# Parameters first on ScalarE's queue, and the constants in two parts

## The chip, the cores and the metric

The kernel runs on one Trainium2 chip as one program on all 8 NeuronCores. No core sends anything to another: each computes the 64 output tokens that it owns, and all it needs of the tokens before them. The metric is the device time in microseconds (us) from start to end of the slowest core.

## What is computed

Two transformer blocks over a sequence of 512 tokens and a width of 1024, in fp32. Only the opening of the first bears on this change: an RMS norm of the input, and then the projection of its result.

```python
def rmsnorm(x, g):
    xf = x.astype(jnp.float32)
    y = xf * lax.rsqrt(jnp.mean(xf * xf, axis=-1, keepdims=True) + EPS)
    return (y * g.astype(jnp.float32)).astype(x.dtype)

def hybrid_mixer(h, positions, ...):
    proj = jnp.einsum("bsd,dc->bsc", h, w_in)        # w_in: 1024 x 2560
    ...                                              # q, k get a rotary embedding by positions
...
h = h + hybrid_mixer(rmsnorm(h, norm_mix_g[l]), positions, ...)
h = h + cross_attention(rmsnorm(h, norm_cross_g[l]), rmsnorm(mem, norm_mem_g[l]), ...)
h = h + conv_ffn(rmsnorm(h, norm_ffn_g[l]), ...)
```

After these come a second block (stick-breaking attention, a gated delta rule, and a mixture of experts whose rows are gathered from HBM) and its output.

## The kernel before, in words

The activations lie transposed: 8 blocks of 128 features by 512 tokens (`xT`, 2 MB). Weights come as tiles of 128 x 1024 fp32 (512 KB), one DMA each, into three buffers `raw`. GpSimd (POOL) splits each tile into a rounded high part `wH` (L1788, one pass) and the rest `wL` (L1793, a second pass that reads `raw` and `wH`), and TensorE multiplies high by high, low by high and high by low (L1816 to L1818), eight blocks to a tile (`one_tile`). `wH` has three buffers, `wL` two, so POOL can be two whole tiles ahead, and the high part of the third.

Each engine has its own program, written out by hand, and semaphores tie them. At the start:

- **SyncE's queue (SP)** issues two pairs of blocks of `xT` (pairs 0 and 2, L1747 and L1748), then all 1445 columns of the constants (`cst`, L1749: identity, ones, the swap matrix of the rotary embedding, masks, frequencies), three weight tiles (L1758), and `memT` (the memory tokens, L1762). Tile 3 waits until POOL has split tile 0.
- **ScalarE's queue (ACT)** issues pairs 1 and 3 of `xT` (L2111, L2112), the parameters `par` (L2113: norm gains, convolution taps), then three small transfers whose semaphore is `few_in`: the lambda vectors, the positions, and `seen`, the mask of the attention (L2114 to L2116).
- **ScalarE** squares the eight blocks as they land (L399, in the order 0 to 7, each pair behind its own semaphore); **VectorE (DVE)** adds the squares up (L407, L410), in the same order.
- **TensorE (PE)** waits for both transfers of `consts_in` (constants and parameters), sums over the partitions with the ones (L1877), and DVE and ACT make the inverse root (L486 to L493). The diagonal `dg` (identity times root, L532) is spread over the partitions by a matmul (L462). For each block DVE multiplies `xT`, gain and root into `tmp` (L554), ACT rounds it to `hH` (L606), and DVE takes the rest as `hL` (L612). With block 0 of both, tile 0 of the weights can begin.
- Behind the norm DVE makes the lambda sums and the rotary angles (L2333 to L2346), for which it waits for all transfers of `few_in` that were issued so far, since one of the constants, `invfreq`, and the positions enter. TensorE sums the squares of `memT` in between (L453).

```python
pe.wait_ge(sems("consts_in"), 32)          # L1869, TensorE, ahead of the first sum
...
eng.wait_ge(sems("consts_in"), 32)         # L2325, DVE
chain(v.tensor_scalar(sc[:, 4:5], PM("subln"), 1.0 - 0.2, None, ALU.mult))
E.wait("both_sums")
norm_dve(E, chain, **NORMS["mix"])
```

Of the kernel before, what the change touches and what calls it, by code (L numbers as in the profile page):

```python
# [32 lines left out]
P = 128  # L33
# [223 lines left out]
def build(nc, a, first=True, second=True):  # L257

    with ExitStack() as ctx:
# [123 lines left out]
        def emptied(E, t):  # L383

            E.eng.wait_ge(sems(f"bank_free{BANK[t]}"), BEFORE_IN_BANK[t] + 1)
# [299 lines left out]
        def second_pe(E, one_tile, rows_tile, turn, h_hi, h_lo):  # L685
# [417 lines left out]
            for n, (p, at, width, to) in enumerate(QUERY_STEPS):  # L1103
                if n == 2:
                    E.after("q_kept0")
                mm = tail_rows(2 + p, ps[to], lambda k: B["h2T"][:, k, :], True, at, width)
                mm.then_inc(stage(f"wq_done{n}"), 1)
                if n == 0:
                    spread_tokens()
                E.after(f"q_kept{n}")  # L1110
                turn_own(ps[TURNED_BANK[n]], B["wqr"][:, p * S + at:p * S + at + width], width // P, f"q_turned{n}")
                E.after(f"q_parts{n}")
                for u in QUERY_UNITS[n]:
                    if u == 0:
                        pe.wait_ge(sems("few_in"), 16 * 5)
                    key_scores(u)
# [289 lines left out]
        def second_dve(E, chain):  # L1406
# [255 lines left out]
            v.tensor_tensor(m, m, y, ALU.add).then_inc(stage("merged"), 1)  # L1662
            E.eng.wait_ge(sems("few_in"), 16 * 7)
            E.after("out2_done")
# [80 lines left out]
        def _(sp):  # L1745
            x_blocks = a["xT"].rearrange("(n k p) t -> n p k t", p=P, k=2)
            sp.dma_start(xT[:, 0:2, :], x_blocks[0]).then_inc(sems("x_in0"), 16)  # L1747
            sp.dma_start(xT[:, 4:6, :], x_blocks[2]).then_inc(sems("x_in2"), 16)  # L1748
            sp.dma_start(cst[:], a["consts"]).then_inc(sems("consts_in"), 16)  # L1749
            def load_tile(t):  # L1750
# [9 lines left out]
            for t in range(N_TILES - LATE_LOADS):  # L1760
                if first and t == RAWS:
                    sp.dma_start(B["memT"][:], a["memT"].rearrange("(k p) t -> p k t", p=P)).then_inc(sems("mem_in"), 16)  # L1762
                load_tile(t)
# [45 lines left out]
        def _(pe):  # L1809
# [61 lines left out]
            if first:  # L1871
# [27 lines left out]
                def exchange(b):  # L1899

                    emptied(E, TILE["in_qk"] + b)
                    if b == 0:
                        emptied(E, TILE["in_u"] + 7)
                    E.at("roped", b - 1)
                    nc.tensor.matmul(ps[3 + b % 2][:, :], C("swap"), B["qkT"][:, b, :], start=True,
# [202 lines left out]
        def _(eng):  # L2108
            E = side(eng, "act")
            x_blocks = a["xT"].rearrange("(n k p) t -> n p k t", p=P, k=2)  # L2110
            eng.dma_start(xT[:, 2:4, :], x_blocks[1]).then_inc(sems("x_in1"), 16)  # L2111
            eng.dma_start(xT[:, 6:8, :], x_blocks[3]).then_inc(sems("x_in3"), 16)  # L2112
            eng.dma_start(par[:], a["params"][:, 0:N_KEPT]).then_inc(sems("consts_in"), 16)  # L2113
            eng.dma_start(B["attT"][:, 1, 0:256], a["params"][:, N_KEPT:N_PARAM]).then_inc(sems("few_in"), 16)  # L2114
# [184 lines left out]
        def _(eng):  # L2299
# [20 lines left out]
            if first:  # L2320
# [9 lines left out]
                lams = B["attT"][:, 1, :]  # L2330
                eng.wait_ge(sems("few_in"), 16 * 3)
                for n in range(2):
                    chain(v.tensor_tensor(lams[:, 256 + 64 * n:320 + 64 * n], lams[:, 128 * n:128 * n + 64], lams[:, 128 * n + 64:128 * n + 128], ALU.mult))  # L2333
                    v.tensor_reduce(sc[:, n:n + 1], lams[:, 256 + 64 * n:320 + 64 * n], AX, ALU.add).then_inc(sems("lam_sums"), 1)
                ang, y = B["att"][:, 0, :], B["att"][:, 1, :]
                eng.wait_ge(sems("few_in"), 16 * 3)
                chain(v.tensor_copy(B["attT"][:, 0, :], B["pos"][:]))
# [86 lines left out]
                def maxima(u):  # L2424
# [4 lines left out]
                    if u == 0:  # L2429
                        eng.wait_ge(sems("few_in"), 16 * 3)  # L2430
                    chain(v.tensor_tensor(z, z, B["seen"][:, SEEN[i]:SEEN[i + 1]].unsqueeze(1).to_broadcast([P, 2, P * (i + 1)]), ALU.add))
# [49 lines left out]
                for u in range(19):  # L2481
# [10 lines left out]
                    if u > 2 and u % TB == 2:  # L2492
                        h = (u - 3) // TB
                        for b in range(2):
                            E.wait("xo_hi")
                            v.tensor_tensor(hL[:, 2 * h + b, :], ps[6 + b][:, :], hH[:, 2 * h + b, :].bitcast(F32),
                                                     ALU.subtract).then_inc(sems("xo_taken"), 1)
                eng.wait_ge(sems("few_in"), 16 * 4)

# [231 lines left out]
```

## Time and profile before

| | |
|---|---|
| median of 3 runs | 1499.51 us (1495.89 to 1500.41) |
| the profiled execution's own time | 1494.59 us |
| its span, on its slowest core, core 5 | 1492.8 us |
| spans of the 8 cores | 1470.3 to 1492.8 us |
| busy share on core 5 | PE 89%, DVE 62%, POOL 47%, ACT 28% |
| first matmul of a weight tile, core 5 | 24.32 us from the span's start |

A view of the profile counts from the first instruction of its core. A row of the timeline gives start, length (both us), engine, line, operation, what is written from what, and in square brackets how long the engine had been idle and what released it. "SPq" and "ACTq" are the issue of a DMA, not its transfer; the DMA views give the time from issue to landing.

### The profile page before, as it was taken

Reading aid. Unit: us, or ns where it says so; the run is one execution under the profiler, and the core shown is the slowest. Engines: PE = TensorE matmul, PEld = TensorE weight load, DVE = VectorE, ACT = ScalarE, POOL = GpSimd, SP = SyncE. Lnnn points to the kernel's source line nnn. Section 1 sums busy time; section 2 is a strip of 40 time slices with the busy share of each in tenths; the row PEclk is TensorE's granted clock in tenths of the full one; section 3 lists DMA queues with packets and bytes.
Section 4 is the critical chain, followed back from the end, with each engine's and each line's share of the span. In section 5 each row is a group of like instructions: output and inputs, shape, how many; then the busy total and the mean of one; then the engine's idle time right before and its main releaser. Section 6 shows DMA issues by size and latency. Waiting matters only on the chain.

```text
span 1492.8 us, 16527 instructions; the slowest of 8 cores (1470.3 to 1492.8 us)
## 1 busy us (share of the span) xinstructions
PE 1322.9 (89%) x6209; PEld 965.9 (65%) x6209; DVE 921.2 (62%) x1396; ACT 421.8 (28%) x918; POOL 700.8 (47%) x430
## 2 busy tenths in 40 slices
PE   4999999999999999999999999999988888545665
PEld 2877777787677888888887877887555862201000
DVE  6899874643579999999215521737853531775343
ACT  3210553223322212121102313452343530233222
POOL 2555436653356777777665535424601310333331
PEclk9999999999999999999999999999989997755555
DMA  6222212321122223222222234212345538599997
GB/s 209 86 93 91 67 62 87 104 85 57 57 71 97 89 98 99 99 99 96 90 96 85 85 114 144 68 56 71 120 130 183 188 113 275 176 344 345 331 345 267
DMA packets 47167, 200.48 MB, mean 134 GB/s; under 512 B 4720, under 2 KB 6000, under 8 KB 38896
## 3 DMA queue, kind: packets, MB, share of 16 engines
q1 hardware_dynamic: 35392, 125.27, 25.3%
q0 software_dynamic: 9216, 67.11, 13.1%
q10 hardware_dynamic: 2480, 7.04, 1.7%
q8 instruction: 49, 0.80, 0.2%
q14 instruction: 30, 0.25, 0.0%
HBM read 199.15 MB, written 0.26 MB: 134 GB/s over the span
## 4 chain that ended last, share of the span: by engine, by line
PE 50%; DVE 22%; DMA 13%; issue 7%; POOL 4%; ACT 3%; DVEq 0%; ACTq 0%; POOLq 0%
DMA sb_ring<-in_experts,sb_expert 11%; PE banks L1816 10%; PE banks L1818 10%; PE banks L1817 10%; DVE sb_sq L2531 7%; DVE sb_tmp L2541 3%; PE banks L724 2%; DVE sb_sq L2529 2%; DMA sb_raw<-in_weights 2%; DVE sb_zL L612 1%; POOL sb_wL L1793 1%; PE banks L1962 1%; PE banks L453 1%; PE banks L934 1%; PE banks L1865 1%
## 5 line engine op out<-in xcount | busy, mean ns | idle before, releaser
L1793 POOL TENSOR_TENSOR sb_wL<-sb_raw,sb_wH 128x1024 fp32r<-128x1024 f32 x159 | 386.6, 2432 | 402.2 <-PE banks L1818 373.9
L1816 PE MATMUL banks<-sb_hH,sb_wH 128*128 128x512 f32 x696 | 279.3, 401 | 7.7 <-DVE sb_hL L612 3.8
L1818 PE MATMUL banks<-sb_hH,sb_wL 128*128 128x512 f32 x696 | 272.8, 392 | 0.0
L1817 PE MATMUL banks<-sb_hL,sb_wH 128*128 128x512 f32 x696 | 272.6, 392 | 0.0
L1788 POOL TENSOR_SCALAR sb_wH<-sb_raw 128x1024 fp32r<-128x1024 f32 x159 | 202.0, 1270 | 53.0 <-DMA sb_raw<-in_weights 53.0
L1123 PE MATMUL banks<-sb_ring,sb_pick 128*64 128x512 f32 x256 | 113.3, 999 | 81.6 <-ACT sb_pick L1358 81.6
L1816 PEld LDWEIGHTS banks<-sb_hH,sb_wH 128*128 128x128 f32 x696 | 131.5, 189 | 42.7 <-POOL sb_wL L1793 5.4
L1804 POOL DMA_INDIRECT sb_ring<-in_experts,sb_expert x64 | 64.1, 1002 | 198.5 <-PE banks L1123 116.1
L1818 PEld LDWEIGHTS banks<-sb_hH,sb_wL 128*128 128x128 f32 x696 | 131.6, 189 | 28.0
L1817 PEld LDWEIGHTS banks<-sb_hL,sb_wH 128*128 128x128 f32 x696 | 131.7, 189 | 27.2 <-issue 1.4
L2531 DVE SCALAR_TENSOR_TENSOR sb_sq<-sb_uab,sb_params,sb_sq 128x512 f32<-128x512 f32 x88 | 145.3, 1652 | 3.1
L1730 DVE SCALAR_TENSOR_TENSOR sb_tmp<-sb_ring,sb_htok 128x1024 f32<-128x1024 f32 x64 | 77.5, 1225 | 91.5 <-DMA sb_ring<-in_experts,sb_expert 91.4
L1123 PEld LDWEIGHTS banks<-sb_ring,sb_pick 128*64 128x64 f32 x256 | 19.3, 195 | 174.4 <-ACT sb_pick L1358 169.3
L2384 DVE SCALAR_TENSOR_TENSOR banks<-sb_cpad,sb_params,banks 128x512 f32<-128x512 f32 x120 | 88.1, 753 | 1.9
L1816 PE MATMUL banks<-sb_zH,sb_wH 128*128 128x512 f32 x176 | 68.7, 390 | 0.4 <-issue 0.3
L1817 PE MATMUL banks<-sb_zL,sb_wH 128*128 128x512 f32 x176 | 68.5, 389 | 0.0
L1818 PE MATMUL banks<-sb_zH,sb_wL 128*128 128x512 f32 x176 | 68.5, 389 | 0.0
L1384 POOL TENSOR_TENSOR sb_tmp<-sb_below,sb_consts 128x512 f32<-128x512 f32 x16 | 20.1, 1269 | 86.3 <-PE banks L934 86.1
L2267 ACT ACTIVATE sb_sq<-sb_sq 128x512 f32<-128x512 f32 x22 | 13.9, 634 | 156.6 <-DVE sb_sq L2531 156.6
L1352 ACT ACTIVATE sb_gelu<-sb_dot 128x1 f32<-128x1 f32 x64 | 13.0, 204 | 120.0 <-DVE sb_tmp L1730 120.0
L2554 DVE TENSOR_TENSOR sb_xT<-sb_xT,banks 128x512 f32<-128x512 f32 x8 | 5.5, 686 | 66.2 <-PE banks L1818 66.2
L2541 DVE TENSOR_TENSOR sb_tmp<-sb_sq 128x512 f32<-128x512 f32 x22 | 41.4, 1882 | 0.0
(464 smaller groups left out, 2451.8 us busy)
## 6 DMA issues: line engine op xcount, KB each, us to landing
sb_raw<-in_weights SPq DMA_DIRECT2D x207, 512.0 KB, 3.2
sb_tA<-in_weights SPq DMA_DIRECT2D x4, 2048.0 KB, 14.2
sb_tB<-in_weights SPq DMA_DIRECT2D x1, 2048.0 KB, 23.8
sb_tB<-in_weights ACTq DMA_DIRECT2D x1, 2048.0 KB, 13.8
sb_tC<-in_weights ACTq DMA_DIRECT2D x1, 2048.0 KB, 25.4
sb_tC<-in_weights SPq DMA_DIRECT2D x1, 2048.0 KB, 13.2
sb_xT<-in_xT SPq DMA_DIRECT2D x2, 512.0 KB, 7.9
sb_xT<-in_xT ACTq DMA_DIRECT2D x2, 512.0 KB, 8.7
```

The costliest lines, as they stand in the source:

```text
L724: mm = pe.matmul(out[f * OWN:f * OWN + OWN, at:at + width], k, w[:, f * S + at:f * S + at + width], start=start, stop=stop, skip_group_che ...
L1123: mm = pe.matmul(ps[6][f * OWN:f * OWN + OWN, :], B["pick"][:, n % 4, :], ring[:, n % RING, D + f * S:D + f * S + S], start=False, stop=(n ...
L1730: v.scalar_tensor_tensor(out=tmp[:, 2 * (n % 2):2 * (n % 2) + 2, :].rearrange("p a t -> p (a t)"), in0=ring[:, n % RING, 0:D], scalar=1.0, ...
L1788: nc.gpsimd.tensor_scalar(wH[:, n % HIS, :], raw[:, t % RAWS, :], 1.0, 0.0, ALU.mult, ALU.add).then_inc(sems("weights_hi"), 1)
L1793: nc.gpsimd.tensor_tensor(wL[:, n % LOS, :], raw[:, t % RAWS, :], wH[:, n % HIS, :].bitcast(F32), ALU.subtract).then_inc(sems("weights_lo" ...
L1804: pool.indirect_dma_start(out=ring[:, n % RING, :], out_offset=None, in_=a["experts"], in_offset=bass.IndirectOffsetOnAxis(ap=B["expert"][ ...
L1816: pe.matmul(out, hi, H, start=start, stop=False)
L1817: pe.matmul(out, hi, L, start=False, stop=False)
L1818: return pe.matmul(out, lo, H, start=False, stop=stop)
L2384: ins = v.scalar_tensor_tensor(out=sum_, in0=x, scalar=w, in1=sum_, op0=ALU.mult, op1=ALU.add)
L2531: ins = v.scalar_tensor_tensor(out=to, in0=u[:, k:S + k], scalar=PM("ffn_w", wcol + k), in1=to, op0=ALU.mult, op1=ALU.add)
L2541: v.tensor_tensor(tmp[:, n % 4, :], sq[:, 2 * s, :], sq[:, 2 * s + 1, :], ALU.mult).then_inc(sems("v_ready"), 1)
```

## The change

The parameters are issued first on ScalarE's queue, ahead of its two pairs of `xT`. Of the constants only the first 256 columns (identity and ones) go out ahead of the weight tiles; the other 1189 go out behind the third tile, ahead of `memT`, and count on `few_in`. So each wait on `few_in` is for one transfer more, and TensorE gets such a wait ahead of its first use of the swap matrix.

```diff
 @block.sync
-            sp.dma_start(cst[:], a["consts"]).then_inc(sems("consts_in"), 16)
+            sp.dma_start(cst[:, 0:2 * P], a["consts"][:, 0:2 * P]).then_inc(sems("consts_in"), 16)
...
             for t in range(N_TILES - LATE_LOADS):
-                if first and t == RAWS:
+                if t == RAWS:
+                    sp.dma_start(cst[:, 2 * P:N_CONST], a["consts"][:, 2 * P:N_CONST]).then_inc(sems("few_in"), 16)
                     sp.dma_start(B["memT"][:], a["memT"].rearrange("(k p) t -> p k t", p=P)).then_inc(sems("mem_in"), 16)
                 load_tile(t)
...
 @block.scalar
+            eng.dma_start(par[:], a["params"][:, 0:N_KEPT]).then_inc(sems("consts_in"), 16)
             eng.dma_start(xT[:, 2:4, :], x_blocks[1]).then_inc(sems("x_in1"), 16)
             eng.dma_start(xT[:, 6:8, :], x_blocks[3]).then_inc(sems("x_in3"), 16)
-            eng.dma_start(par[:], a["params"][:, 0:N_KEPT]).then_inc(sems("consts_in"), 16)
...
 TensorE, in exchange(b), ahead of the first matmul with the swap matrix
                     if b == 0:
                         emptied(E, TILE["in_u"] + 7)
+                        pe.wait_ge(sems("few_in"), 16 * 4)
...
 DVE, ahead of the lambda sums, and again ahead of the angles
-                eng.wait_ge(sems("few_in"), 16 * 3)
+                eng.wait_ge(sems("few_in"), 16 * 4)
...
 (the four later waits on few_in likewise: 3 to 4, 4 to 5, 5 to 6, 7 to 8)
```

SyncE's queue from the kernel's start, before:

```order
L1747 DMA sb_xT<-in_xT 128x2x512
L1748 DMA sb_xT<-in_xT 128x2x512
L1749 DMA sb_consts<-in_consts 128x1445
L1758 DMA sb_raw<-in_weights 128x1024 x3
L1762 DMA sb_memT<-in_memT 128x8x256
L1758 DMA sb_raw<-in_weights 128x1024 [waits weights_lo] x135
```

and with the change (its lines from there on are numbered one higher):

```order
L1747 DMA sb_xT<-in_xT 128x2x512
L1748 DMA sb_xT<-in_xT 128x2x512
L1749 DMA sb_consts<-in_consts 128x256
L1758 DMA sb_raw<-in_weights 128x1024 x3
L1762 DMA sb_consts<-in_consts 128x1189
L1763 DMA sb_memT<-in_memT 128x8x256
L1758 DMA sb_raw<-in_weights 128x1024 [waits weights_lo] x135
```

The three weight tiles now follow 256 columns of constants in place of 1445, and `memT` follows the same columns as before.

ScalarE's queue and its first work, before:

```order
L2111 DMA sb_xT<-in_xT 128x2x512
L2112 DMA sb_xT<-in_xT 128x2x512
L2113 DMA sb_params<-in_params 128x440
L2114 DMA sb_attT<-in_params 128x256
L2115 DMA sb_pos<-in_pos 128x512
L2116 DMA sb_seen<-in_seen 128x1280
L2127 ACT_TABLE_LOAD
L399 ACTIVATE sb_sq<-sb_xT 128x512 [waits x_in0] x2
L399 ACTIVATE sb_sq<-sb_xT 128x512 [waits x_in1] x2
L399 ACTIVATE sb_sq<-sb_xT 128x512 [waits sq_used,x_in2] x2
L399 ACTIVATE sb_sq<-sb_xT 128x512 [waits sq_used,x_in3] x2
```

and with the change:

```order
L2113 DMA sb_params<-in_params 128x440
L2114 DMA sb_xT<-in_xT 128x2x512
L2115 DMA sb_xT<-in_xT 128x2x512
L2116 DMA sb_attT<-in_params 128x256
L2117 DMA sb_pos<-in_pos 128x512
L2118 DMA sb_seen<-in_seen 128x1280
L2129 ACT_TABLE_LOAD
```

The parameters have passed two pairs of `xT`; what ScalarE computes, and in what order, is as it was.

## Rows read from the trace of the kernel before

**Rows 1.** Spans and granted TensorE clock of the cores (the slowest, and the fastest)
```profile
core 0: 1470.3 us, clock 0.929
...
core 5: 1492.8 us, clock 0.916
```
**Rows 2.** Stretches of core 5: length, PE, PEld, DVE, ACT, POOL, clock, DMA, GB/s
```profile
0.00:24.30 24.30, 3.94 (x10) 2.30 (x11) 9.98 (x20) 7.21 (x12) 7.64 (x9) 1.00 0.89 255
...
46.70:100.00 53.30, 53.24 (x235) 43.15 (x235) 50.05 (x78) 9.56 (x17) 32.01 (x18) 1.00 0.27 89
```
**Rows 3.** The chain of waits from the start, core 5: start, length, what
```profile
1.80 13.04 DMA sb_params<-in_params
...
35.29 2.78 DVE sb_att L2345
...
39.54 0.70 DVE sb_att L2345
```
**Rows 4.** DMAs by issue, core 5: size of one, us from issue to landing
```profile
sb_xT<-in_xT SPq DMA_DIRECT2D x1, 512.0 KB, 9.4
sb_xT<-in_xT ACTq DMA_DIRECT2D x1, 512.0 KB, 10.7
sb_consts<-in_consts SPq DMA_DIRECT2D x1, 722.5 KB, 11.6
sb_params<-in_params ACTq DMA_DIRECT2D x1, 220.0 KB, 13.0
sb_raw<-in_weights SPq DMA_DIRECT2D x1, 512.0 KB, 14.4
...
sb_seen<-in_seen ACTq DMA_DIRECT2D x1, 640.0 KB, 20.8
...
sb_memT<-in_memT SPq DMA_DIRECT2D x1, 1024.0 KB, 24.2
```
**Rows 5.** Timeline, core 5: the squares, their adds and the wait behind them
```profile
10.71 2.44 ACT L399 ACTIVATE sb_sq<-sb_xT 128x512 f32<-128x512 f32 x4 [1.42 <-DMA sb_xT<-in_xT]
11.37 3.08 DVE L410 TENSOR_TENSOR sb_dg<-sb_dg,sb_sq 128x512 f32<-128x512 f32 x4 [0.71 <-ACT sb_sq L399]
14.87 0.15 DVE L2326 TENSOR_SCALAR sb_sc<-sb_params 128x1 f32<-128x1 f32 x1 [0.42 <-DMA sb_params<-in_params]
```
**Rows 6.** The same wait on core 4, and the last pair of squares on core 3
```profile
16.84 0.15 DVE L2326 TENSOR_SCALAR sb_sc<-sb_params 128x1 f32<-128x1 f32 x1 [1.82 <-DMA sb_params<-in_params]
...
12.45 1.15 ACT L399 ACTIVATE sb_sq<-sb_xT 128x512 f32<-128x512 f32 x2 [0.80 <-DMA sb_xT<-in_xT]
13.11 1.49 DVE L410 TENSOR_TENSOR sb_dg<-sb_dg,sb_sq 128x512 f32<-128x512 f32 x2 [0.46 <-ACT sb_sq L399]
```
**Rows 7.** Timeline, core 5: POOL's splits beside DVE's low parts, and the first matmul
```profile
16.70 1.04 POOL L1788 TENSOR_SCALAR sb_wH<-sb_raw 128x1024 fp32r<-128x1024 f32 x1 [16.24 <-DMA sb_raw<-in_weights]
...
21.27 2.36 POOL L1793 TENSOR_TENSOR sb_wL<-sb_raw,sb_wH 128x1024 fp32r<-128x1024 f32 x1
22.60 1.57 DVE L612 TENSOR_TENSOR sb_hL<-sb_tmp,sb_hH 128x512 fp32r<-128x512 f32 x1
23.58 1.50 POOL L1788 TENSOR_SCALAR sb_wH<-sb_raw 128x1024 fp32r<-128x1024 f32 x1
24.32 0.77 PE L1816 MATMUL banks<-sb_hH,sb_wH 128*128 128x512 f32 x1 [3.20 <-DVE sb_hL L612]
24.75 0.86 DVE L612 TENSOR_TENSOR sb_hL<-sb_tmp,sb_hH 128x512 fp32r<-128x512 f32 x1
26.19 0.68 DVE L612 TENSOR_TENSOR sb_hL<-sb_tmp,sb_hH 128x512 fp32r<-128x512 f32 x1
```
**Rows 8.** Timeline, core 5: first uses of the memory tokens, of few_in, and TensorE's last wait
```profile
31.88 1.32 ACT L399 ACTIVATE sb_sq<-sb_memT 128x256 f32<-128x256 f32 x4
32.62 0.22 DVE L2333 TENSOR_TENSOR sb_attT<-sb_attT 128x64 f32<-128x64 f32 x1
...
45.67 1.05 PE L453 MATMUL banks<-sb_consts,sb_sq 128*128 128x1 f32 x8 [0.25 <-ACT sb_sq L399]
```

More of the change, by code:

```diff
@@ L1114, in second_pe @@
                     if u == 0:
-                        pe.wait_ge(sems("few_in"), 16 * 5)
+                        pe.wait_ge(sems("few_in"), 16 * 6)
                     key_scores(u)
@@ L1662, in second_dve @@
             v.tensor_tensor(m, m, y, ALU.add).then_inc(stage("merged"), 1)
-            E.eng.wait_ge(sems("few_in"), 16 * 7)
+            E.eng.wait_ge(sems("few_in"), 16 * 8)
             E.after("out2_done")
@@ L2335, in _ @@
                 ang, y = B["att"][:, 0, :], B["att"][:, 1, :]
-                eng.wait_ge(sems("few_in"), 16 * 3)
+                eng.wait_ge(sems("few_in"), 16 * 4)
                 chain(v.tensor_copy(B["attT"][:, 0, :], B["pos"][:]))
@@ L2429, in maxima @@
                     if u == 0:
-                        eng.wait_ge(sems("few_in"), 16 * 3)
+                        eng.wait_ge(sems("few_in"), 16 * 4)
                     chain(v.tensor_tensor(z, z, B["seen"][:, SEEN[i]:SEEN[i + 1]].unsqueeze(1).to_broadcast([P, 2, P * (i + 1)]), ALU.add))
@@ L2497, in _ @@
                                                      ALU.subtract).then_inc(sems("xo_taken"), 1)
-                eng.wait_ge(sems("few_in"), 16 * 4)
+                eng.wait_ge(sems("few_in"), 16 * 5)
                 add_tiles("co", gained=("norm_ffn", B["fH"], B["fL"]), kept=B["keep"][:])
```

## The prediction

> **What bounds the kernel now.** I read the cores first, then the busy time by stretches, then the chain of waits from the start, and then, instruction by instruction, the first 46 us. Core 5 is the slowest [rows 1]. From 46.70 us to 100 us TensorE is busy 53.24 of 53.30 us [rows 2], so there a later or an earlier start is handed on unchanged; before that, in the first 24.30 us, it is busy for 3.94 us only. The change touches nothing but that opening, so at most some of 24 us of 1492.8 is at stake, and all of it lies on the path.
>
> What holds the opening is read from the chain of waits: 13.04 us of it are the transfer of the parameters, up to 14.84 us [rows 3], and TensorE's sum waits for the same semaphore as DVE's row at 14.87 us, which follows at once [rows 5]. That looks like a big target, but the row beside it tells what is next. DVE adds up the squares until 11.37 + 3.08 = 14.45 us, and is then idle for only 0.42 us before the parameters are there [rows 5]. The reader should see that the 13 us are not on offer, only the 0.42. On core 4 the same wait is 1.82 us [rows 6]. The second thing that holds the start is less plain. The first matmul of a weight tile (24.32 us) waits for DVE's first `hL`. That row took 1.57 us, while the same operation takes 0.68 us at 26.19; between 22.60 and 23.63 POOL ran its subtraction L1793. The second `hL` took 0.86 us beside POOL's L1788 [rows 7]. So POOL's work on tiles 1 and 2 costs the norm 0.89 + 0.18 = 1.07 us. The weights themselves are no wait: tile 0 is split well before its first matmul.
>
> Landings on core 5, issue plus time to landing [rows 4]: `xT` pair 2 at 10.64 (issued 1.24), pair 3 at 12.0 (issued 1.30), constants at 13.35 (1.75), parameters at 14.8 (1.80), tile 0 at 16.64 (2.24), `seen` at 24.4 (3.56), `memT` at 28.2 (3.98).
>
> **The change part by part.**
>
> *Parameters first.* They no longer hold the sum: gain up to 0.42 us. But their 220 KB now go ahead of pairs 1 and 3 on the same queue. Pair 3 was already just in time: the four squares at 10.71 took 2.44 us where four of 0.61 at the pace of the other groups take 2.19, and DVE's adds behind them had some 0.26 us to spare (square 6 ends at about 12.65, its add starts at 11.37 + 2 x 0.77 = 12.91) [rows 5]. How far pair 3 slips no row shows, so I bound it. Lower end 0: the second queue has 594 KB less in front of its tiles, and pair 3 could be served as fast as before. Upper end 2.8 us: that is what the parameters took behind pair 3 (12.0 to 14.8), beside the long rows of the constants. At the 255 GB/s of the whole core in this stretch [rows 2] 220 KB are 0.86 us, if both queues share the delay; at half of that, if ScalarE's queue bears it alone, 1.7 us. I take 1.3 us, between these two, well under the upper end because the long rows of the constants are gone. Then pair 3 lands at 13.3. From the start of the last two squares to the end of the adds core 3 took 13.11 + 1.49 - 12.45 = 2.15 us [rows 6], so the sum can start at 13.3 + 2.15 = 15.45 in place of 14.87: +0.58 us. The break-even slip is 14.87 - 2.15 - 12.0 = 0.72 us. The Trainium skill, DMA: Bandwidth & Descriptors, section "Issuing engines are not separate DMA queues", says that DMAs issued by ScalarE and SyncE run on the same 16 engines and interleave, so that a second queue saves only issue time; with its limit of 358 GB/s to a core, 220 KB would be an estimated 0.6 us, under the break-even, and the start a gain of about 0.1 us. The trace agrees that both queues are served at once, but pair 3 landed 1.4 us behind pair 2, issued 0.06 us apart, so the shares are not even.
>
> *Constants cut to identity and ones.* 594 KB leave SyncE's queue ahead of tile 0. Nothing computes on them before DVE's angles at 33.85. Tile 0 landed 16.64 - 13.35 = 3.29 us behind the constants and pair 2 at 10.64; with 128 KB of constants (about 0.5 us at the 2.71 us for 722 KB) it lands near 10.64 + 0.5 + 2.8 = 13.9 us, some 2.5 us earlier. POOL's two splits of 1.04 + 2.36 us and their gaps (3.43 a tile, 16.70 to 20.13) then end near 13.9 + 6.9 = 20.8 us, in place of 23.63. The first `hL`, at 22.60 + 0.58 = 23.2, no longer meets a subtraction, nor (with L1788 of tile 2 done near 22) a first pass: **-1.07 us**. What POOL newly meets are DVE's last adds, which read two tensors in SBUF too: L1788 from 13.9 to 15.0 beside two adds of 0.69. Bounds: 0, and the 0.89 us of a full meeting with L1793 for each of two adds, 1.8 us. L1788 cost a DVE row 0.18 [rows 7], and it is the nearest: **+0.2 us**. The Trainium skill, SBUF — State Buffer, section "Who interferes with whom", says that a DVE instruction with two inputs in SBUF and a GpSimd one that reads SBUF exclude each other, and the later one waits until the other is done. The row agrees nearly: `hL` started at 22.60 and ended 0.54 us after POOL's instruction. By that rule the add would stand still up to a whole L1788, 1.04 us, and the sum would come out 0.8 us later than mine.
>
> *The rest of the constants, and the waits.* They go out behind tile 2, and `memT` has the same bytes ahead of it, so it stays near 28.2; its squares start at 31.88 [rows 8]: hidden by 3.7 us. `few_in` was complete with `seen` at 24.4, and the constants' rest lands before `memT`; DVE asks at 32.62 [rows 8], so the raised wait is free with 4 us of cover, and would cost only what it lands beyond that. Behind it stand the angles and then ScalarE's sigmoid, on which TensorE waits last, 0.25 us at 45.67 [rows 8]. TensorE's new wait, ahead of the swap matrix, comes after ten weight tiles, later than 100 us: nothing. The later waits count one more of a transfer long landed. One more DMA issue on SyncE's queue, 0.5 us, ahead of `memT`: covered the same way.
>
> *Sum*, core 5: +0.58 (sum starts later) - 1.07 (meeting with POOL gone) + 0.2 (meeting with the adds) = **-0.3 us**. DVE, ACT, POOL and TensorE keep their distances behind the first matmul (DVE's 2.78 us row at 35.29 [rows 3] is a meeting with L1793 that is started by the end of tile 0, and moves with it), so the end moves by the same. Against the profiled execution: 1494.6 - 0.3 = 1494.3. That execution lies 4.9 us below the median of the three runs, so I forecast for the median 1499.5 - 0.3 = **1499.2 us**.
>
> **The rivals.**
>
> *Both gains arrive.* Pair 3 slips by less than 0.72 us, the adds end at 14.45, and the sum is -0.42 - 1.07 = -1.5 us: 1498.0. For it: the queue of SyncE is relieved, and core 4's wait of 1.82 us shows that elsewhere more is to be had. Against it: pair 3 is late already. With core 4's wait, at most -2.9 us.
>
> *The parameters only change places with the input, and POOL falls on the adds.* If pair 3 slips the full 2.8 us it lands at 14.8, the adds end at 16.95, and the last two meet POOL's L1793 of tile 0 (15.1 to 17.4): up to 1.8 us. The sum starts at 18.7, +3.9 us; with the -1.07 it is +2.8: 1502.3. If in addition the shift lets DVE's angles meet L1793 once more (2.78 in place of 0.70 us [rows 3], 2.1 more, and TensorE's wait of 0.25 us behind them longer by it), it is +4.9: 1504.4, slower. It decides from a slip of 2 us on, with tile 0 landing before 14.5. Against it: before, that slip of 2.8 us ran beside rows of 5780 bytes, which are no longer there.
>
> *The change does nothing that the end sees.* The opening's gain is on the chain, but the slowest core is set elsewhere: spans differ by 22.5 us, with granted clocks of 0.929 and 0.916 [rows 1]. Then 1499.5, whatever the first 25 us do.
>
> **How the numbers follow.** My forecast has 0.5, both gains 0.25, nothing at the end 0.13, the bad meeting 0.12, of which a third passes +4.5 us. A measurement of this kernel can tell 0.3%, 4.5 us, from no change; the three runs alone lie that far apart. All cases but the tail of one are inside that. What is left for the outer classes is mostly the scatter of a median, whose single runs reached 1495.9 and 1494.6. So faster 0.08, same 0.87, slower 0.05. The range: the cases span -2.9 to +4.9, and with the scatter of -3.6 to +0.9 around the median seen before, 8 in 10 lie from 1494.5 to 1502.5.
>
> **What would show it.** In the profile after: parameters landing near 5 us; pair 3 near 13.3; DVE's adds ending near 15.5, and the sum at once behind them, no longer behind a DMA; POOL's first split near 14 us; the first `hL` at 0.7 us; the first weight matmul within 1 us of 24.0; `memT` and the rest of the constants landed before 29. Wrong would be: pair 3 below 12.7 (second case), an add that takes over 1.5 us (third), a DVE wait on `few_in`, or a median outside 1495 to 1504.

## The result, and the profile after

The changed kernel took 1503.95 us (median of 15 runs) against 1500.41 us of the kernel before, run beside it: a ratio of 1.0025, with a 95% interval of 1.0015 to 1.0036. That is some 3.8 us slower, and 1503.95 lies above the forecast range (1494.5 to 1502.5). It is less than the 0.3% by which the prediction told slower from the same, but its interval leaves no change out. (The three runs that the prediction had, and the longer set, agree: 1499.5 and 1500.4.) The two medians take in executions of a slower state with a lower granted clock; the ratio is formed from the fast executions alone.

The profiled execution took 1500.81 us, with a span of 1499.0 us on core 7. Six of the eight cores have a longer span than before. The medians of the two dies went from 1487.6 to 1493.8 and from 1488.4 to 1496.1 us, the first at a granted clock of 0.922 before and 0.919 after, the second at 0.919 both times:

```profile
core 5: 1498.1 us, clock 0.915
...
core 7: 1499.0 us, clock 0.920
die 0 (median of its cores): 1493.8 us, clock 0.919
die 1 (median of its cores): 1496.1 us, clock 0.919
```

The chain of waits of the changed kernel, core 7, up to the first sum on TensorE (start, length, what). It answers to [rows 3]:

```profile
1.24 11.00 DMA sb_xT<-in_xT
12.26 0.64 ACT sb_sq L399
12.93 0.70 DVE sb_dg L410
...
15.31 1.35 DVE sb_dg L410
...
16.75 2.65 DVE sb_dg L410
...
19.50 1.35 DVE sb_dg L410
20.85 0.14 issue
20.98 1.85 PE banks L1878 x8
```

The parameters have left the chain. In their place stands a pair of `xT`, and behind it six adds of squares, of which three take 1.35, 2.65 and 1.35 us in place of 0.70.

Which pair it is, the DMA view by issue tells (core 7, us from issue to landing; it answers to [rows 4]):

```profile
sb_xT<-in_xT SPq DMA_DIRECT2D x1, 512.0 KB, 7.8
sb_params<-in_params ACTq DMA_DIRECT2D x1, 220.0 KB, 6.4
...
sb_xT<-in_xT ACTq DMA_DIRECT2D x1, 512.0 KB, 11.0
...
sb_xT<-in_xT SPq DMA_DIRECT2D x1, 512.0 KB, 9.6
...
sb_xT<-in_xT ACTq DMA_DIRECT2D x1, 512.0 KB, 14.1
sb_raw<-in_weights SPq DMA_DIRECT2D x1, 512.0 KB, 12.6
```

With the issues at 0.75, 0.76, 1.24, 1.25, 1.75 and 2.25 us these are landings at 8.6 (pair 0), 7.2 (parameters), 12.2 (pair 1), 10.8 (pair 2), 15.8 (pair 3) and 14.8 (tile 0). Both pairs of ScalarE's queue are late, and tile 0, issued half a microsecond after pair 3, lands a microsecond ahead of it.

The timeline of core 7 shows what tile 0 did there (it answers to [rows 5] and [rows 7]):

```profile
12.26 2.19 ACT L399 ACTIVATE sb_sq<-sb_xT 128x512 f32<-128x512 f32 x4 [2.53 <-DMA sb_xT<-in_xT]
12.93 7.91 DVE L410 TENSOR_TENSOR sb_dg<-sb_dg,sb_sq 128x512 f32<-128x512 f32 x6 [2.37 <-ACT sb_sq L399]
14.95 1.17 POOL L1789 TENSOR_SCALAR sb_wH<-sb_raw 128x1024 fp32r<-128x1024 f32 x1 [14.49 <-DMA sb_raw<-in_weights]
15.89 1.15 ACT L399 ACTIVATE sb_sq<-sb_xT 128x512 f32<-128x512 f32 x2 [1.44 <-DMA sb_xT<-in_xT]
16.20 2.65 POOL L1794 TENSOR_TENSOR sb_wL<-sb_raw,sb_wH 128x1024 fp32r<-128x1024 f32 x1
18.82 1.49 POOL L1789 TENSOR_SCALAR sb_wH<-sb_raw 128x1024 fp32r<-128x1024 f32 x1
...
28.65 0.69 DVE L612 TENSOR_TENSOR sb_hL<-sb_tmp,sb_hH 128x512 fp32r<-128x512 f32 x1
29.49 0.77 PE L1817 MATMUL banks<-sb_hH,sb_wH 128*128 128x512 f32 x1 [2.32 <-DVE sb_hL L612]
```

Set the three long adds beside POOL's rows. The one at 15.31 ends at 16.66, and POOL's L1789 had ended at 16.12. The one at 16.75 ends at 19.40; L1794 had ended at 18.85. The one at 19.50 ends at 20.85; L1789 had ended at 20.31. Each add ends 0.54 or 0.55 us after the instruction of POOL that was running when it started. In [rows 7] it is the same: 22.60 + 1.57 = 24.17, and L1793 ended at 23.63; 24.75 + 0.86 = 25.61, and L1788 ended at 25.08. So an add that reads two tensors in SBUF does not lose a share; it waits for the end of POOL's instruction. The first `hL` at 28.65, which met nothing, took 0.69 us. The same holds on all eight cores of all 14 kernels that were profiled for this document: in their openings 202 adds or low parts started while POOL was splitting a tile, and 197 of them ended 0.53 to 0.56 us after POOL's instruction. The other five had started within its last 0.06 us; two of these waited for POOL's next instruction as well.

The core with the longest span changes from run to run, so what follows is compared by the median of the eight cores, each read from its own timeline (us from the span's start):

| | before | after |
|---|---|---|
| pair 0, pair 1 of `xT` landed | 7.5, 7.9 | 7.2, 11.5 |
| pair 2, pair 3 landed | 11.2, 12.4 | 10.0, 15.8 |
| parameters, tile 0 landed | 15.6, 16.8 | 6.8, 14.4 |
| the seven adds ended | 14.96 | 20.34 |
| six adds L410, length of their rows together | 4.57 | 7.36 |
| first sum on TensorE | 15.66 | 20.49 |
| first weight matmul | 24.53 | 29.00 |
| first weight load for a matmul with the swap matrix | 90.6 | 94.9 |
| last weight load for a score matmul of the mixer | 209.7 | 213.8 |
| first expert matmul (L1123) | 1291.5 | 1296.5 |

The opening is 4.5 us longer, and it is handed on: 4.3 us at the swap matrix, 4.1 at the end of the scores, 5.0 at the experts. No later loss is needed to explain the measured 3.8 us.

### The profile page after: what moved, and what is told of

It reads as the page before. It is cut to its first block, busy times and chain, and to the rows that moved or that the text cites. A ratio compares the mean times of both kernels' runs of the same rounds, so it can differ in the third digit from the quotient of the medians.

```text
span 1499.0 us, 16528 instructions; the slowest of 8 cores (1485.9 to 1499.0 us)
## 1 busy us (share of the span) xinstructions
PE 1317.4 (88%) x6209; PEld 961.5 (64%) x6209; DVE 923.7 (62%) x1396; ACT 421.1 (28%) x918; POOL 701.8 (47%) x430
## 2 busy tenths in 40 slices
DMA packets 47311, 200.48 MB, mean 134 GB/s; under 512 B 4736, under 2 KB 6144, under 8 KB 39040
## 4 chain that ended last, share of the span: by engine, by line
PE 45%; DVE 28%; DMA 13%; issue 8%; POOL 3%; ACT 3%; DVEq 0%; ACTq 0%; POOLq 0%
DMA sb_ring<-in_experts,sb_expert 11%; PE banks L1817 9%; PE banks L1819 9%; PE banks L1818 8%; DVE sb_sq L2533 7%; DVE banks L2386 3%; DVE sb_tmp L2543 3%; PE banks L724 2%; DVE sb_sq L2531 2%; DMA sb_raw<-in_weights 2%; DVE sb_zL L612 1%; POOL sb_wL L1794 1%; PE banks L1964 1%; PE banks L453 1%; PE banks L1123 1%
## 5 line engine op out<-in xcount | busy, mean ns | idle before, releaser
L1794 POOL TENSOR_TENSOR sb_wL<-sb_raw,sb_wH 128x1024 fp32r<-128x1024 f32 x159 | 387.2, 2435 | 406.6 <-PE banks L1819 376.8
L1789 POOL TENSOR_SCALAR sb_wH<-sb_raw 128x1024 fp32r<-128x1024 f32 x159 | 202.2, 1272 | 54.1 <-DMA sb_raw<-in_weights 54.1
L1123 PE MATMUL banks<-sb_ring,sb_pick 128*64 128x512 f32 x256 | 114.5, 1008 | 84.4 <-ACT sb_pick L1358 84.4
L1123 PEld LDWEIGHTS banks<-sb_ring,sb_pick 128*64 128x64 f32 x256 | 19.3, 197 | 178.6 <-ACT sb_pick L1358 172.8
L2269 ACT ACTIVATE sb_sq<-sb_sq 128x512 f32<-128x512 f32 x22 | 13.9, 632 | 156.6 <-DVE sb_sq L2533 156.6
## 6 DMA issues: line engine op xcount, KB each, us to landing
sb_tB<-in_weights ACTq DMA_DIRECT2D x1, 2048.0 KB, 14.5
sb_tC<-in_weights SPq DMA_DIRECT2D x1, 2048.0 KB, 14.8
```

Source lines behind the costliest of these rows:

```text
L1123: mm = pe.matmul(ps[6][f * OWN:f * OWN + OWN, :], B["pick"][:, n % 4, :], ring[:, n % RING, D + f * S:D + f * S + S], start=False, stop=(n ...
L1789: nc.gpsimd.tensor_scalar(wH[:, n % HIS, :], raw[:, t % RAWS, :], 1.0, 0.0, ALU.mult, ALU.add).then_inc(sems("weights_hi"), 1)
L1794: nc.gpsimd.tensor_tensor(wL[:, n % LOS, :], raw[:, t % RAWS, :], wH[:, n % HIS, :].bitcast(F32), ALU.subtract).then_inc(sems("weights_lo" ...
```

## The experiments

Two things were open. Why was pair 3 late by more than the upper end of what I had allowed, and pair 1 too; and how is the loss split between the late input, the meeting with POOL, and the two halves of the change? "Last squares" below is where the last group of ScalarE's squares starts, "adds end" and "first matmul" are as in the table, all medians of eight cores. Ratios are to the kernel before, run on the same chip.

**1. The split of the constants alone.**

```diff
-            eng.dma_start(par[:], a["params"][:, 0:N_KEPT]).then_inc(sems("consts_in"), 16)
             eng.dma_start(xT[:, 2:4, :], x_blocks[1]).then_inc(sems("x_in1"), 16)
             eng.dma_start(xT[:, 6:8, :], x_blocks[3]).then_inc(sems("x_in3"), 16)
+            eng.dma_start(par[:], a["params"][:, 0:N_KEPT]).then_inc(sems("consts_in"), 16)
```

> The split of the constants alone; the parameters stay behind both pairs of xT on ScalarE's queue. Theory (the parameters ahead of xT make pair 3 late, and late adds then meet POOL's early splits): pair 3 is squared at about 11.7 us again (median of the cores; 15.90 in the changed kernel, 11.67 before), the adds end near 15.1, the sum starts near 15.2 (15.66 before), POOL's first split near 14.5, the first weight matmul near 24.0 (24.53 before, 29.00 changed), time 0 to 0.1% under before. Rival (the early weight tiles are what makes pair 3 late, whoever stands ahead of it): last squares at 14 us or later, first weight matmul at 26.5 or later, 0.15% over before.

Measured: last squares 11.24 (the last group holds four squares on most cores; the first of pair 3 starts at 12.25), pairs 1 and 3 landed at 7.9 and 11.7, adds end 14.77, sum 15.12, tile 0 at 15.7, first matmul 23.83; ratio 0.9993 (0.9982 to 1.0004). The rival falls: with the short constants in front, the tiles harm nothing while pair 3 is on time. By itself this half makes the opening 0.7 us shorter, so it does not cause the loss by itself. POOL's first split came at 15.74 us, not near 14.5 as expected: tile 0 is as early as 14.4 only when the parameters go first too.

**2. The parameters first alone.** The constants are whole on SyncE's queue as before, and the counts of `few_in` are as before; the parameters moved. (TensorE keeps the change's wait on `few_in` ahead of the swap matrix, for three transfers; all three had landed some 70 us before it.)

> The parameters first on ScalarE's queue, the constants whole as before. Theory that both halves of the change are needed for the whole loss: pair 3 lands later by the place it gave up, last squares near 15 us (11.67 before), adds end near 17.1, but POOL's subtraction comes only near 18 us, so the adds stay near 4.6 to 4.8 us busy (7.36 changed); first weight matmul near 26 us, +1.5 to +2 on before, time +0.1%. Rival, that the parameters' place alone makes the loss: first weight matmul at 28.5 or later, +0.25%.

Measured: pairs 1 and 3 landed at 12.0 and 17.3, tile 0 at 16.3, adds end 21.84, six adds busy 6.84 us, first matmul 30.49; ratio 1.0041 (1.0028 to 1.0053). My expectation missed, and the rival held: this half alone makes the whole loss, and more (6.0 us at the first weight matmul). Even with the long transfer of the constants in the other queue, tile 0 overtakes pair 3, and POOL meets the adds. The DMA view by issue, core 7:

```profile
sb_xT<-in_xT ACTq DMA_DIRECT2D x1, 512.0 KB, 11.6
...
sb_consts<-in_consts SPq DMA_DIRECT2D x1, 722.5 KB, 12.7
sb_xT<-in_xT ACTq DMA_DIRECT2D x1, 512.0 KB, 16.2
sb_raw<-in_weights SPq DMA_DIRECT2D x1, 512.0 KB, 14.7
```

Pair 3, issued at 1.75 us together with the constants, lands at 17.9; the constants' 722 KB at 14.4 and tile 0 behind them at 16.9.

**3. POOL held until the adds are done.** The changed kernel, with

```diff
+            pool.wait_ge(sems("sq_used"), KB)
             for n, t in enumerate(PARTED):
```

> The changed kernel, with POOL's first split held until DVE's last add of squares is done. Theory (the meeting of the adds with POOL is 2.8 us of the loss): adds busy 4.6 us (7.36 changed), sum near 18.1, first weight matmul near 26.5 to 27.0 (29.00 changed), time 0.15% under the changed one, so about +0.1% on before. Rival (the slip of pair 3 is the whole loss, the adds would be late anyhow): first weight matmul still at 28.5 or later.

Measured: pair 3 at 15.5, adds end 17.66, six adds busy 4.57, first matmul 26.36; ratio 1.0006 (0.9997 to 1.0015). The transfers are those of the changed kernel, so the difference of 2.6 us in the first matmul is the price of the meeting, but for some 0.3 us by which pair 3 landed earlier in this profile. The timeline, core 5 (POOL now waits for the last add):

```profile
14.98 1.15 ACT L399 ACTIVATE sb_sq<-sb_xT 128x512 f32<-128x512 f32 x2 [2.69 <-DMA sb_xT<-in_xT]
15.64 1.49 DVE L410 TENSOR_TENSOR sb_dg<-sb_dg,sb_sq 128x512 f32<-128x512 f32 x2 [1.80 <-ACT sb_sq L399]
17.22 1.04 POOL L1790 TENSOR_SCALAR sb_wH<-sb_raw 128x1024 fp32r<-128x1024 f32 x1 [16.77 <-DVE sb_dg L410]
```

From the start of the last two squares to the end of the adds it is 15.64 + 1.49 - 14.98 = 2.15 us, the number that the prediction took from [rows 6].

**4. Tile rows viewed as two halves.** In the changed kernel the first three tiles' transfers were written as `p (a m) -> p a m` with a = 2.

> The changed kernel, with the first three weight tiles loaded in rows of 2048 bytes in place of 4096, the same bytes in the same order. Theory (the two queues take turns row by row or packet by packet, so the queue with the longer rows gets more of the bytes, and tile 0 runs over pair 3): last squares 0.8 to 1.5 us earlier (15.0 or less, 15.90 changed), POOL's first split 0.5 to 1.5 us later (14.53 changed), first weight matmul 1 to 2.5 us earlier. Rival (both queues share the bytes evenly, whatever the rows): last squares within 0.3 us of 15.90.

The page of the profile counts 47311 packets with the edit and 47311 without: the two halves of a row lie side by side, and the transfer was the same. So it tells nothing of rows. It is a second copy of the changed kernel: pair 3 at 15.1, first matmul 28.41, ratio 1.0022 (1.0010 to 1.0034). Against 15.8 and 29.00 it shows what one profile scatters by, some 0.6 to 0.8 us.

**5. The tiles held until pair 3 has landed.**

```diff
+            sp.wait_ge(sems("x_in3"), 16)
             for t in range(N_TILES - LATE_LOADS):
```

> The changed kernel, with SyncE's queue holding the weight tiles back until pair 3 of xT has landed. Theory (pair 3 is late because the tiles behind the short constants overtake it in the other queue): pair 3 lands at 13.0 to 13.8 us (median of the cores; 15.8 changed, 12.4 before), the adds end near 15.5 and are 4.6 us busy, the sum starts near 15.7; tile 0 lands near 17.5, its splits meet the first low parts, and the first weight matmul is at 24.5 to 25.5 (29.00 changed). Rival (ScalarE's queue is slow by itself, whatever runs beside it): pair 3 at 15 us or later, first weight matmul after 26.5.

Measured: pair 3 at 12.8 (15.8 changed), 1.6 us behind pair 1 at 11.2, adds busy 4.67, first matmul 25.84; ratio 1.0014 (1.0002 to 1.0027). ScalarE's queue is not slow by itself: pair 3 lands 1.6 us behind pair 1 when no tile is beside it, and 4.3 us behind it with the tiles. But the adds end at 16.61, not at 15.5 as expected, the first weight matmul lies just outside the expected 24.5 to 25.5, and with pair 3 at 12.8 the adds can't be waiting for it. What they follow is pair 1: from its squares (11.2 + 0.65) six adds of 0.77 us in a row make 16.5. On core 5 squares and adds run through without a stop, though pair 3 is there at 12.2, where the tiles' issue follows it:

```profile
10.59 3.23 ACT L399 ACTIVATE sb_sq<-sb_xT 128x512 f32<-128x512 f32 x6 [3.35 <-DMA sb_xT<-in_xT]
11.25 4.67 DVE L410 TENSOR_TENSOR sb_dg<-sb_dg,sb_sq 128x512 f32<-128x512 f32 x6 [3.19 <-ACT sb_sq L399]
12.22 1.46 SPq L1758 DMA_DIRECT2D sb_raw<-in_weights  x3
```

**6. Short rows.** The changed kernel with tile 0 in four transfers of 256 columns, in rows of 1024 bytes (POOL waits for all four):

```diff
+                if t < 1:
+                    for q in range(3):
+                        sp.dma_start(raw[:, t, 256 * q:256 * q + 256], W[t][:, 256 * q:256 * q + 256]).then_inc(sems(f"piece{t}"), 16)
+                    sp.dma_start(raw[:, t, 768:D], W[t][:, 768:D]).then_inc(sems(f"raw_in{t}"), 16)
+                    return
```

> The changed kernel, with tile 0 loaded in four pieces of 256 columns, so in rows of 1024 bytes in place of 4096. Theory (the queues take turns by rows or groups of rows, so long rows win bytes): pair 3 lands at 14.5 us or earlier (15.1 to 15.8 in three kernels with the same transfers) and tile 0 lands behind it, where it landed 1.0 to 1.4 us ahead. Rival (bytes are shared whatever the rows): pair 3 within 15.1 to 15.8 and tile 0 still ahead of it, or pair 3 unchanged and tile 0 later only by its three more issues, 1.5 us.

Measured: 47743 packets, so this edit did reach the queue; pair 3 at 13.6, POOL's first split at 18.73, adds busy 4.67 and ended at 16.62, first matmul 25.89; ratio 1.0016 (1.0004 to 1.0028). The same bytes in rows of a quarter let pair 3 through 1.5 to 2.2 us earlier, and the order of pair 3 and tile 0 turns round. The edit also adds three issues on SyncE's queue (some 0.5 to 0.8 us each), and these can't be told apart from the rows in tile 0's own delay. But on cores 5 and 7 all four pieces were issued by 5 us, and the first of them landed only at 12.1 and 11.6 us, so work stood in that queue all the time.

**7 and 8. The parameters off the sum's wait.** Both are the split alone, the parameters with a semaphore of their own:

```diff
-            pe.wait_ge(sems("consts_in"), 32)
+            pe.wait_ge(sems("consts_in"), 16)
...
-                eng.wait_ge(sems("consts_in"), 32)
+                eng.wait_ge(sems("consts_in"), 16)
+                E.wait("both_sums")
+                root_dve(E, chain, 1, KB, 1.0 / D)
+                diagonal(E, 0)
+                eng.wait_ge(sems("par_in"), 16)
+                spread_out(E, 0, KB, lambda g, k: xT[:, k, :], lambda g, k: PM("norm_mix", k), S, HS, None, "h_ready", [])
                 chain(v.tensor_scalar(sc[:, 4:5], PM("subln"), 1.0 - 0.2, None, ALU.mult))
-                E.wait("both_sums")
-                norm_dve(E, chain, **NORMS["mix"])
```

in 7 with the parameters third on ScalarE's queue,

> The split of the constants alone (parameters third on ScalarE's queue, as before), and the parameters with a semaphore of their own: TensorE's first sum waits for identity and ones only, DVE for the parameters only ahead of its first multiplication by the gain. Theory: no core's sum waits for the parameters (core 1 with the split alone: sum 1.70 us behind its adds), sum 0.15 us behind the adds on all cores, first weight matmul near 23.6 (23.83 with the split alone, 24.53 before), time 0.05 to 0.1% under before. Rival (nothing left to gain, or the earlier start meets POOL more): first weight matmul 24 or later, time as before.

in 8 behind identity and ones on SyncE's.

> As the one with the parameters' own semaphore, but the parameters issued on SyncE's queue, behind identity and ones and ahead of the tiles. Theory: both queues have 1024 KB of xT first, so pair 3 lands near 12 us as before; the parameters near 13.5, tile 0 some 0.8 us later than with the split alone (15.7), which keeps POOL off the adds; first weight matmul 23.5 to 24.2, time 0 to 0.1% under before. Rival (any 220 KB early cost the input): pair 3 after 13 us, first weight matmul 25 or later.

Measured, 7: the sum 0.15 us behind the adds on all cores, as expected, first matmul 23.76; ratio 1.0006 (0.9992 to 1.0021). 8: pair 3 at 11.8, parameters at 13.8, tile 0 at 16.9, sum 14.84, but the first `hL` took 1.58 us and the first matmul was at 24.19; ratio 1.0010 (1.0000 to 1.0021). The openings are 0.8 and 0.3 us shorter than before, and the time doesn't show it: both ratios lie above 1, that of 8 with its interval just touching 1.0000, which a shorter opening doesn't explain. Against 7, a tile that comes two microseconds later gives back part of the gain in 8, since POOL's subtraction then meets the first `hL` for longer.

**9. Pair 2 ahead of pair 1.** Experiment 5, with ScalarE squaring (and so DVE adding) the pairs in the order 0, 2, 1, 3.

> The kernel with the tiles held back until pair 3 has landed, and the pairs of xT squared and added in the order 0, 2, 1, 3 in place of 0, 1, 2, 3. Theory (with POOL and the tiles out of the way, what is left of the loss is pair 1, which lands at 11.2 us behind pair 2 at 10.4, with six adds of 0.77 us in a row behind it): the adds of pair 2 run while pair 1 is under way, the adds end 0.6 to 1.1 us earlier (15.5 to 16.0, 16.61 with the held tiles alone) and the sum with them. Rival (pair 3 or the adds' own pace sets the end): adds end within 0.3 us of 16.61.

Measured: pairs 2, 1, 3 at 10.5, 11.5, 13.6; adds end 16.00 (16.61 in experiment 5), sum 16.14. That is the lower edge of what was expected, with pair 3 itself 0.8 us later here; it speaks for pair 1 as what held experiment 5, but not by much more than a profile scatters. The first matmul was at 26.51, later than in 5, as the first `hL` took 2.35 us beside POOL. Ratio 0.9998 (0.9979 to 1.0017).

**10. Another small transfer ahead.** The kernel before, with the 128 KB of lambda vectors (rows of 1024 bytes) ahead of pair 1 in place of the 220 KB:

```diff
+            eng.dma_start(B["attT"][:, 1, 0:256], a["params"][:, N_KEPT:N_PARAM]).then_inc(sems("few_in"), 16)
             eng.dma_start(xT[:, 2:4, :], x_blocks[1]).then_inc(sems("x_in1"), 16)
```

> The kernel before, with only the 128 KB of lambda vectors (rows of 1024 bytes) issued ahead of pair 1 on ScalarE's queue, in place of the parameters' 220 KB. Theory A (the queues take turns, so what counts is that a transfer stands ahead of pair 1, not its bytes): pair 1 lands at 10.3 us or later (7.9 before, 11.2 to 11.5 with the parameters first). Theory B (the slip goes by the bytes ahead): pair 1 slips by 128/220 of what it did, or by 128 KB at ScalarE's queue's pace of about 114 KB/us: at 9.0 to 9.9 us. By either the first weight matmul is later than before (24.53), at 26.5 or later, and the time 0.1% or more over before.

Measured: pairs 0, 2 at 6.1, 9.8; pairs 1, 3 at 11.6 and 16.8; adds end 21.16, first matmul 29.81. Pair 1 is nearly as late with 128 KB ahead of it as with 220 KB (12.0 in experiment 2, the same kernel otherwise; 11.5 in the changed one), and so is pair 3 (16.8 against 17.3). The bytes ahead count for 0.5 us at most: theory A. The profile's opening is 5.3 us longer, and still 5.1 us at the swap matrix and 5.2 at the experts, while the measured ratio is only 1.0007 (0.9986 to 1.0027). That interval leaves the 0.35% out; the set was small and its runs of the kernel before scattered, and I have no other reason for it.

**11. Identity and ones first on SyncE's queue,** with the split alone.

> The split of the constants alone (parameters behind both pairs on ScalarE's queue), with identity and ones, 128 KB, issued first on SyncE's queue, ahead of pairs 0 and 2. Theory (the two queues are served in turns, transfer beside transfer, whichever queue and whatever source; a small one ahead shifts the pairs of its queue one turn back): pair 0 lands at 10 us or later (7.4 with the split alone), behind pair 1, and pair 2 at 14 us or later (11.0); the adds end at 17 or later, first weight matmul 26.5 or later. Rival (only ScalarE's queue, or only reads from the parameters' tensor, are slow; or bytes alone count): pair 0 at 8 to 8.5 us, pair 2 at 11.5 to 12, first weight matmul within 1 us of 23.83.

Measured: pairs 1, 3 at 6.0, 10.9; pairs 0, 2 at 8.8, 12.8; adds end 17.30, first matmul 25.95 (+2.1 on the split alone); ratio 1.0014 (0.9988 to 1.0039). Pair 0 and the first weight matmul lie outside both expectations; only the adds' end fits the theory. The other queue's pairs come forward by 1.9 and 0.8 us, and the queue with the small transfer in front falls behind, as with ScalarE's; but by 1.4 and 1.8 us, where 10 cost ScalarE's 3.7 and 4.4. So it isn't peculiar to one queue or one source tensor, and it isn't symmetric.

**12. One small transfer ahead on both queues.** The changed kernel, with identity and ones first on SyncE's queue as well.

> The changed kernel, with identity and ones first on SyncE's queue too, so that both queues have one small transfer ahead of their two pairs. Theory (turns): the pairs are beside each other again, pairs 0 and 1 land within 1 us of each other at 8.3 to 9.5 us, pairs 2 and 3 at 12 to 13.5 (changed: 7.2, 11.5, 10.0, 15.8), which is the 348 KB ahead at 280 KB/us; the adds end at 15.5 to 16.5 and the first weight matmul is at 24.5 to 26 (29.00 changed). Rival (anything ahead on ScalarE's queue costs it 3 to 4 us): pair 1 at 11 us or later again.

Measured: pairs 0, 1 at 8.6, 9.7; pairs 2, 3 at 12.1, 13.3; tile 0 at 14.6; adds end 16.30, first matmul 25.06; ratio 1.0001 (0.9988 to 1.0014). With the parameters still first on their queue, pair 1 lands 1.8 us earlier and pair 3 2.5 us earlier than in the changed kernel, merely because the other queue starts with something small too. DMA by issue, core 5:

```profile
sb_params<-in_params ACTq DMA_DIRECT2D x1, 220.0 KB, 3.7
sb_consts<-in_consts SPq DMA_DIRECT2D x1, 128.0 KB, 2.9
...
sb_xT<-in_xT SPq DMA_DIRECT2D x1, 512.0 KB, 7.2
sb_xT<-in_xT ACTq DMA_DIRECT2D x1, 512.0 KB, 8.1
```

The rival, a fixed price for anything ahead on ScalarE's queue, falls. Pair 1 was expected within 1 us of pair 0 and at 9.5 at the latest, and missed both by 0.1 to 0.2 us.

None of these beats the kernel before by more than its interval; the split alone (1) has the earliest first weight matmul but one and the lowest ratio.

## Why the prediction was wrong

*What bounds the opening.* Right. The parameters' 13 us were worth only what stood behind the adds, and on none of the cores would it have been more than 1.82 us.

*How far pair 3 slips: the step that failed.* I took 1.3 us, with an upper end of 2.8. Measured: 3.4 us (15.8 against 12.4), beyond even the upper end, and 4.9 us in experiment 2. I priced the parameters by their bytes, and by the time that they had taken at their old place. What counts is what runs beside: the pairs that had gone two by two, 0 with 1 and 2 with 3, were set one step apart, and pair 3 then ran beside a weight tile. Experiment 10 shows that the bytes ahead hardly matter (128 KB did nearly the same), 5 that pair 3 is late almost only with the tiles beside it (12.8), and 12 that a small transfer in the other queue puts most of it right (13.3; of pair 1's slip about half). Experiment 6 speaks for the tiles' long rows as a part of it (13.6). How exactly the two queues share I can't say: pairs 1 and 2 have the same rows, and yet pair 2 took 2.8 us behind pair 0 and pair 1 took 4.7 behind the parameters; 11 shows the same in the other direction at half the size.

The limit of 358 GB/s from the Trainium skill (DMA: Bandwidth & Descriptors), by which the slip would have been an estimated 0.6 us, was further off still. It prices the bytes alone, and the row of [rows 4] that I had beside it (pair 3 1.4 us behind pair 2, issued with it) pointed to the uneven shares that decided.

*Pair 1: a term that was missing.* I had looked at pair 3 only. Pair 1 slipped by 3.6 us, to behind pair 2, and the adds come in a fixed order: from pair 1 on six adds of 0.77 us stand in a row. In experiments 5 and 6, with pair 3 at 12.8 and 13.6 and POOL out of the way, the adds still ended at 16.6. That alone is 1.65 us on 14.96. In the changed kernel pair 3 was so late that it hid this term (17.66 in experiment 3), but pair 1's slip is why the last add of pair 2 was late enough to meet POOL too.

*The meeting with the adds: right in kind, mis-sized.* I took 0.2 us from a row where L1788 had cost an `hL` 0.18, called 1.8 the upper end, and set the sum by the rule of the Trainium skill 0.8 us above mine. The six adds took 2.8 us more (7.36 in place of 4.57), and up to 2.6 us of the first matmul come back when POOL is held (experiment 3). 0.18 us was small because that `hL` began 0.33 us before POOL's end, not because such a meeting is cheap. And with pairs 1 and 3 late, three adds met POOL on five of the cores, on core 7 one of them L1794 for 2.10 of its 2.65 us; on the other cores it was two adds or one. By the Trainium skill (SBUF — State Buffer, section "Who interferes with whom") the later of the two waits until the other is done. The rows agree on DVE's side, with the 0.53 to 0.56 us that an add still takes behind POOL's end.

*The gain at the first low part.* Right in kind: the first `hL` takes 0.69 us on all cores after. Core 5's 1.57 had been the worst; by the median it was 0.95, so the gain is some 0.3 us and not 1.07.

*The other parts.* Tile 0 landed earlier than before, but at 14.4 and not at my 13.9. I had put it 2.8 us behind the short constants, where my own row gave 3.29; with that it is 14.4. TensorE first uses the swap matrix at 90.8 us before and 95.1 after, and not later than 100, still far behind the constants' landing. No wait on `few_in` shows in the opening: the constants' rest landed at 25.3, `memT` at 29.4 in place of 27.5, against first uses at 38.8 and 36.9 us on core 7. That the opening is handed on to the end: right.

*The sum,* put right with medians: adds ended at 14.96; pair 1 makes them 16.61 (experiment 5), pair 3 17.66 (experiment 3), the meeting 20.34 (some 0.3 us of this last step are pair 3's, which landed later here than in experiment 3), in all +5.38; TensorE had waited 0.70 us beyond its adds before and waits 0.15 after, -0.55; the first low parts -0.36. Together they are the +4.47 us between the first weight matmuls (24.53 to 29.00), which is 0.30% of 1500 us, inside the measured 0.15 to 0.36%.

*The rivals.* What happened is the mechanism of the case in which the parameters only change places with the input and POOL falls on the adds. I had +3.9 us for the sum's start there (measured +4.8), and gave the case a chance of 0.12. It asked for a slip of 2 us or more with tile 0 before 14.5, and I held against it that the long rows of the constants were gone. The weight tiles have rows of 4096 bytes and had moved into their place, which stood in the change.

## What to carry to other kernels

A transfer that is put ahead of others on one of two queues is not priced by its bytes: it changes which transfers run beside which, so list both queues' orders side by side, before and after, and ask for each consumer which transfer is now alone against a big one. If operands are consumed in a fixed order, look at each of them and not only at the last: behind the second to be needed stands nearly all of the serial work. And where DVE reads two tensors in SBUF beside POOL, price a meeting by what is left of POOL's instruction, not by what one earlier meeting cost; loading weights earlier starts POOL earlier, and that can be worth less than nothing.

## What the runs showed that I had not expected

- 128 KB ahead of a pair on ScalarE's queue made it 3.7 us later, much as 220 KB did (3.6 to 4.1), while the same 128 KB of another tensor ahead on SyncE's queue made its pair 1.4 us later and the other queue's first pair 1.9 us earlier.
- With nothing in the other queue but the end of identity and ones, pair 3 landed 1.6 us behind pair 1 (experiment 5); beside tile rows of 4096 bytes 3.8 to 4.4 us behind it (experiments 3 and 4 and the changed kernel), beside rows of 1024 bytes 2.3 us (experiment 6).
- DVE's add or low part behind a running POOL instruction ended 0.53 to 0.56 us after it in 197 of 202 meetings. The price goes the other way too: POOL's subtraction took 2.65 us or more in place of 2.35 where an add or a low part was still running when it started; one that started later, beside the running subtraction, cost POOL nothing.
